# A hybrid decoder step on eight cores: transfers reordered, a recurrence flag folded into its carry, two weight splits moved

### What does this kernel compute?

```python
h = rmsnorm(x, norm_g)
z = h @ w_in
qa, ka, va, ga, xb, gb, qc, fc, ic, gc = split_columns(z)
o_a = combine_by_denominator(branches).reshape(bsz, s, A_WIDTH) * jax.nn.silu(ga)   # windowed attention
xc = causal_conv(x_pad, conv_w, conv_b)
hb, h_last = rg_lru(xc, h0, w_a, b_a, w_x, b_x, lam)                                # h[t] = a[t] h[t-1] + u[t]
o_b = hb * jax.nn.silu(gb)
oc, s_fin = hgrn2(q, 1.0 - g, v, jnp.log(g), s0)                                    # gated linear recurrence
y = x + concatenate([o_a, o_b, o_c]) @ w_out
```

### What does the change do?

Five edits. (1) SP's loads of x tiles leave the step `X3`, except for the first two, and become steps `LX` at the fifth event of a visit. (2) The first two loads of stored halves (`L` of visits 8 and 9) move from after events 49 and 55 to after events 34 and 44. (3) The steps `s1` and the steps `s5` of the sample's cache come ahead of the other steps of their event (`front` before `post`), so ahead of that event's evacuation and of its weight step. (4) Splits 34 and 35 move from after events 100 and 102 to after 102 and 104. (5) In `l5` the flag multiplies the carry as it is stored (with the flag of the next group), the sample's 8 columns are scanned apart, from the sample's start state, and one copy with a stride writes both last columns.

```diff
-    post, E = defaultdict(list), len(ev)
+    front, post, E = defaultdict(list), defaultdict(list), len(ev)
...
-            post[max(last, pO + 2 + 6 * (v - own_visit))].append(("L", v))
+            at = {1: pO - 7, 2: pO + 3}.get(v - own_visit, pO + 2 + 6 * (v - own_visit))
+            post[max(last, at)].append(("L", v))
...
             post[e0 + at_k[k] - early].append(step)
+        post[e0 + 4] += [("LX", s), ("LX", s + 1)]
...
-        post[max(users[i - SLOTS]) + max(0, 2 * (i - NW) + 5)].append(("W", i))
+        post[max(users[i - SLOTS]) + max(0, 2 * (i - NW) + 7) * (i >= NW - 2)].append(("W", i))
...
-        post[pO + 4 + k] += [("s1", k)]
+        front[pO + 4 + k] += [("s1", k)]
...
-        post[pO + 12 + r] += [("s5", r)]
+        front[pO + 12 + r] += [("s5", r)]
...
-        steps += post[i]
+        steps += front[i] + post[i]
...
-            elif k == "X3":
+            elif k == "LX" or k == "X3" and s[1] < 2:
                 load_x(s[1] + XR)
...
-                link(TT(r_[:, 0:1], r_[:, 0:1], pc(PFLAG, g), ALU.mult))
+                first = 0.0 if g == 0 else l_last[:, c:c + 1]
                 if own:
-                    link(STT(out=i_[:, OWN:OWN + 1], in0=r_[:, OWN:OWN + 1], scalar=pc(PH0, c), in1=i_[:, OWN:OWN + 1], op0=ALU.mult, op1=ALU.add))
-                    link(V.memset(r_[:, OWN:OWN + 1], 0.0))
-                first = 0.0 if g == 0 else l_last[:, c:c + 1]
-                link(V.tensor_tensor_scan(l_h[:, 0:n], r_[:, 0:n], i_[:, 0:n], first, ALU.mult, ALU.add))
+                    V.tensor_tensor_scan(l_h[:, OWN:NO], r_[:, OWN:NO], i_[:, OWN:NO], pc(PH0, c), ALU.mult, ALU.add)
+                link(V.tensor_tensor_scan(l_h[:, 0:OWN], r_[:, 0:OWN], i_[:, 0:OWN], first, ALU.mult, ALU.add))
                 if own:
-                    V.tensor_copy(small[:, c, 6:7], l_h[:, OWN - 1:OWN])
-                    V.tensor_copy(small[:, c, 7:8], l_h[:, NO - 1:NO])
+                    V.tensor_copy(small[:, c, 6:8], l_h[:, OWN - 1:NO:NT])
                     dve.wait_ge(S["gated"], 15)
                     TT(mix[:, 3 + c, :], mix[:, 3 + c, :], l_h[:], ALU.mult).then_inc(S["l_scan"], 1)
                 else:
-                    V.tensor_copy(l_last[:, c:c + 1], l_h[:, OWN - 1:OWN]).then_inc(S["l_scan"], 1)
+                    TT(l_last[:, c:c + 1], l_h[:, OWN - 1:OWN], pc(PFLAG, g + 1), ALU.mult).then_inc(S["l_scan"], 1)
```

### What does the profiler show before the change?

One profiled execution on the slowest core, in us unless ns is written; L12 is line 12 of the kernel. 1 busy time (PEld: TensorE's weight loads), 2 busy tenths in 40 slices (PEclk: granted clock), 3 DMA queues, 4 the chain that ended last, 5 costly groups with the idle time before them and its releaser, 6 DMA issues.

```text
span 747.3 us, 16896 instructions; the slowest of 8 cores (741.5 to 747.3 us)
## 1 busy us (share of the span) xinstructions
PE 698.9 (94%) x5240; PEld 652.4 (87%) x5240; DVE 446.6 (60%) x1049; ACT 368.9 (49%) x805; POOL 178.4 (24%) x213
## 2 busy tenths in 40 slices
PE   1899989999999899999999999879999999999995
PEld 1899989998798899888898898678999999998995
DVE  6655645544463245655557457776867767689734
ACT  5433433434362165365556656755545545457532
POOL 0021422210002100000000003144533435358430
PEclk9999999999998799999999999998999999999999
DMA  7457894374776714505321501438130321302202
GB/s 221 148 190 253 272 306 173 134 208 148 226 230 197 203 37 135 152 28 147 73 102 30 162 22 57 131 105 271 55 114 22 135 82 55 114 23 86 87 1 80
DMA packets 38549, 97.44 MB, mean 130 GB/s; under 512 B 15464, under 2 KB 23936, under 8 KB 33200
## 3 DMA queue, kind: packets, MB, share of 16 engines
q1 hardware_dynamic: 38464, 96.37, 41.6%
HBM read 73.47 MB, written 23.28 MB: 129 GB/s over the span
## 4 chain that ended last, share of the span: by engine, by line
PE 75%; DMA 9%; DVE 7%; issue 3%; ACT 2%; POOL 1%; SPq 1%; DVEq 0%; ACTq 0%; POOLq 0%
PE z L1389 19%; PE z L1390 17%; PE z L1391 17%; PE g L1419 3%; PE g L1449 3%; PE sc L1531 2%; DMA d_v<-v_st 2%; PE sc L1476 2%; PE o L1553 2%; DMA x_raw<-x 2%; DMA s_kv<-vc 2%; PE g L1543 1%; PE sc L1460 1%; DVE x_raw L1089 1%; DMA d_lo<-h_lo 1%
## 5 line engine op out<-in xcount | busy, mean ns | idle before, releaser
L1389 PE MATMUL z<-h_hi,w_hi 128*128 128x256 f32 (+1 forms) x942 | 281.6, 299 | 9.2 <-DVE h_lo L1095 6.8
L1390 PE MATMUL z<-h_lo,w_hi 128*128 128x256 f32 (+1 forms) x942 | 271.8, 288 | 0.0
L1391 PE MATMUL z<-h_hi,w_lo 128*128 128x256 f32 (+1 forms) x942 | 271.4, 288 | 0.0
L1389 PEld LDWEIGHTS z<-h_hi,w_hi 128*128 128x128 f32 x942 | 184.7, 196 | 17.5 <-issue 14.2
L1390 PEld LDWEIGHTS z<-h_lo,w_hi 128*128 128x128 f32 x942 | 185.0, 196 | 0.2
L1391 PEld LDWEIGHTS z<-h_hi,w_lo 128*128 128x128 f32 x942 | 184.6, 196 | 0.0
L1389 PE MATMUL z<-w_hi,h_hi 128*128 128x384 f32 (+1 forms) x272 | 94.6, 348 | 0.0
L1391 PE MATMUL z<-w_hi,h_lo 128*128 128x384 f32 (+1 forms) x272 | 91.5, 336 | 0.0
L1390 PE MATMUL z<-w_lo,h_hi 128*128 128x384 f32 (+1 forms) x272 | 91.5, 336 | 0.0
L774 POOL TENSOR_TENSOR l_i<-l_i,l_sq 128x256 f32<-128x256 f32 (+1 forms) x24 | 18.6, 794 | 189.8 <-DVE l_sq L1280 189.8
L763 POOL TENSOR_TENSOR h_lo<-x_raw,h_hi 128x1024 fp32r<-128x1024 f32 (+1 forms) x14 | 34.0, 2428 | 116.4 <-ACT h_hi L853 116.4
(11 more groups left out here) (276 smaller groups left out, 1215.6 us busy)
## 6 DMA issues: line engine op xcount, KB each, us to landing
h_hi<-d_hi SPq DMA_DIRECT2D x13, 1024.0 KB, 7.7
h_lo<-d_lo SPq DMA_DIRECT2D x13, 1024.0 KB, 10.2
w_big<-w SPq DMA_DIRECT2D x22, 512.0 KB, 6.2
x_raw<-x SPq DMA_DIRECT2D x15, 512.0 KB, 5.6
d_hi<-h_hi SPq DMA_DIRECT2D x7, 1024.0 KB, 6.4
d_lo<-h_lo SPq DMA_DIRECT2D x7, 1024.0 KB, 10.4
wo_raw<-wo SPq DMA_DIRECT2D x9, 512.0 KB, 4.0
d_v<-v_st SPq DMA_DIRECT2D x16, 192.0 KB
```

What stands on the lines that cost most here:

```text
L1389: mm(dst, a_hi, b_hi, start=start, stop=False)
L1390: mm(dst, a_hi, b_lo, start=False, stop=False)
L1391: return mm(dst, a_lo, b_hi, start=False, stop=stop)
```

### How long did it take before?

| | us |
|---|---|
| median of 3 runs | 746.95 (746.82 to 747.58) |
| the profiled execution, its own time | 748.84 |
| its span, slowest core (core 3) | 747.3 |
| TensorE busy, core 3 | 698.9 (94%) |
| VectorE, ScalarE, POOL busy, core 3 | 446.6, 368.9, 178.4 |

### What was predicted before the run?

TensorE, busy 698.9 of 747.3 us, was the bound; only waits and half clock could return. Terms 3.9 + 10.6 − 2.0 + 2.0 + 1.95 = 16.45 gave 730.5 after run adjustment, forecast 731.0 us (chance 0.50), range 726.5 to 737.

### What happened to the run time?

Run time went down by 1.4%.

The changed kernel takes 735.98 us (median of 4 runs, 735.61 to 738.37) against 747.27 for the kernel before on the same chip (746.82 to 748.17, 4 runs): ratio 0.9857, 95% interval 0.9839 to 0.9875. That is 11.3 us faster; 16 were forecast. The profiled execution took 735.61. Its slowest core is now core 0 (span 734.1); core 3, which was slowest before, has 733.1.

What follows compares the result with a forecast made beforehand.

Steps and rivals of the forecast that it cites:

- K pieces late by 6 us: Rival, sample attention: the pair's 7.7 us price falls in full, with 3 us of half clock; 736 us, chance 0.12.
- x loads: First pass: loads behind the stores remove a 2.4 us row-sum wait and 1.5 of half clock; gain 3.9 us.
- V pieces: Sample attention: V cache pieces no longer late, removing waits and half clock; 10.1 to 11.1 us possible, 10.6 taken.
- pair ahead of the K piece: Second 2 MB h pair, moved to event 44 right ahead of the first K piece, delays it; loss 2.0 us.
- recurrence: Second pass's last recurrence tile: two products off the chain give 0.8 us, less half clock 1.2; gain 2.0.
- third pass start: Two own tiles shortened, 1.3 us, and split 34 off VectorE's path, TensorE's 0.8 wait covered; together 1.95 us.
- I take 3.0 instead of 1.0, a loss of 2.0.: K piece wait behind the moved pair: anywhere from 0 to some 6 us, taken as 3.0 against 1.0 before.
- the prediction's own price: The 2 MB h pair holds the transfer queue 7.7 us, from landing times of a V piece and the pair.
- this argument for core 1 alone: Core 1 gains about 1.9 more at V, lacks half clock elsewhere and a K wait; ends up to 1 us behind core 3.
- The rival in which the loads become the bound: First pass: x loads landing some 21 us after issue delay ScalarE's square, five times 3.9; about 750 us, chance 0.03.
- The price that it named for split 35: Third pass start: split 35 ends only just ahead of its product; without cover TensorE waits up to 1 us.
- the signs listed at its end: Right: also K wait 1 to 4 us; wrong: longer K wait with low clock, x_raw idleness, V waits, last-split wait.

Runs made afterwards that it cites:

- the square: Four kernels, slowest spans: cache pieces ahead of weight step, pair after event 44 734.3 us, after 55 729.4; pieces behind, 736.7 and 740.45.
- f5: Recurrence block as before the change, on the changed kernel with the second h pair behind event 55: 734.80 us, ratio 0.9845.
- e9: Changed kernel with the second h pair issued on ScalarE's queue instead of SyncE's, at the same event 44: 736.69 us, ratio 0.9868.
- e3: Changed kernel with K and V pieces again behind their event's weight step, pair still behind event 44: span 736.7 us, ratio 0.9877.
- e4: Changed kernel with the x loads back at the third preparation step: span 736.9 us, ratio 0.9879.
- g2: The changed kernel itself, no edits, timed again on another set's chip: span 734.3 us, ratio 0.9847.

### Why was the prediction off, step by step?

The time lies inside the range and faster was right, but the likeliest case, 731.0, did not happen. What came is nearest to the rival "K pieces late by 6 us", given 0.12 and 736 us: against its undisturbed 4.85, event 48 lost 6.2 us on core 0 and 6.0 on core 3. That the measured 735.98 meets the rival's 736 so closely is in part luck: its wait of 6 us came as 3.6 and 4.3, with low clock for the rest, and only 2.2 of the 5.0 us above the forecast come from the sum.

By core 3, from its events in the two profiles:

| term | forecast | measured |
|---|---|---|
| x loads (15, 22) | 3.9 | 4.5 |
| V pieces (57, 58) | 10.6 | 10.8 |
| pair ahead of the K piece (48) | −2.0 | −4.9 |
| recurrence (99) | 2.0 | 2.4 |
| third pass start (103 to 106) | 1.95 | 1.5 |
| sum | 16.45 | 14.3 |

Core 3's span fell by 14.2 (747.3 to 733.1). The start is not in these terms: the first event ends between 22.3 and 26.3 us, by core and run, in all profiles, before included. On core 3 the first six events took 0.65 us longer after the change, and events outside the table gave as much back.

- **The step that failed: "I take 3.0 instead of 1.0, a loss of 2.0."** The loss in event 48 was 4.9 us on core 3 and 6.2 on core 0. The wait itself, bounded between 0 and 6 and put in the middle, was 4.3 us on core 3 and 3.6 on core 0. The low clock behind it, 1.65 us more on core 3 (10.81 for the event, less 4.85 undisturbed, less 4.31 of wait) and 2.6 on core 0, was not in the sum at all, though the prediction's first paragraph had shown that a wait costs more than itself. The trace of before could have said more about the wait. Its window of 183 to 200 us on core 3 (below) has a DMA share of 0.82, so 17 us hold 3.1 of idle time, against the 7.7 that the pair needs by the prediction's own price. The 4.6 left over are near the 4.3 measured. On core 0 the share before was 0.77 for 180 to 197 us, which leaves 3.8, against 3.6 measured. This is an estimate made after the result; no further placement has tested it.

```profile
183.00:200.00 17.00, 16.19 (x114) 13.52 (x112) 9.54 (x23) 7.91 (x17) 0.00 (x0) 1.00 0.82 230
```

- **The slowest core changed.** Core 0 had no K wait before and so lost more there (4.85 to 11.04 us) and had less to win elsewhere (its x term is 1.7); its span fell by 7.4 only, and in the profiled execution it sets the time now, 1.0 above core 3. The prediction had this argument for core 1 alone. In the three other runs after the change cores 1, 4 and 0 were the slowest, so which core pays most changes from run to run.
- **The 1.9 us** by which the profiled execution of before lay above the median were taken off the forecast. The one after lies 0.4 below its median. So the 5.0 us between 731.0 and 735.98 are 2.2 of the sum (16.45 less 14.3), 1.0 of the other core, 2.3 of this shift, less the 0.5 that the forecast had added for core 1.
- **V pieces:** right in size, but the reason had one cause too many. "Moved ahead of the weight load ..., and the pair is gone": either suffices to about 1 us, as the square shows, and the pair's move was not needed.
- **x loads:** right to 0.6 us, 0.5 of which is event 15, which the forecast had no term for. The rival in which the loads become the bound did not come: with 17.9 and 18.9 us to land they stood below the 21 that it wanted, not by much.
- **Recurrence:** right. On core 0, at full clock in that window before and after, event 99 fell from 7.79 to 6.93 us, near the 0.8 taken for the chain; on core 3 the clock makes it 2.4. The two sizes that had no row were close: a scan of 8 columns takes 0.23 us (0.2 was taken), and own tiles follow each other every 1.45 us.
- **Third pass:** the part in own tiles came (f5: 1.7 us), the 0.65 left of the 1.95 for split 34 did not. Cores 0 and 3 still have the wait of 0.8; on cores 1 and 2 event 103 is about 1 us shorter than on these, and event 105 about 1 us longer, so nothing is won. The moved POOL half now meets VectorE's scan. The prediction named exactly this catching for the flag product and did not ask what POOL's half of split 34 would run into. The price that it named for split 35 showed on two cores: TensorE waits for its low half, 0.5 us on core 6 (below) and 0.4 on core 7. The half clock stayed, as forecast: a mean of 0.85 over 23 us is 6.9 us at the lower level, and 0.74 over 13 us was 6.8 before. The Trainium skill's rule (SBUF — State Buffer, "SBUF: two separate sides"), that VectorE instructions with two SBUF inputs take turns with GpSimd's, agrees with the 1.85 us row.

```profile
PE z L1388 <- DVE w_lo L1102: 0.5, 1, 0.5
```

Of the signs listed at its end, those for a right forecast came (no late x_sum wait, none on V, clock 1.00 from 225 to 255 us, the wait of 3.2 at 2.1), and with them three of those for a wrong one: the clock down behind the K wait, ScalarE idle on x_raw (1.21 us, at no cost to TensorE), and on cores 6 and 7 the wait on the last split.

### What carries over to other kernels?

Moving a big transfer out of one tight place can put it into another: price it at the DMA engines' busy share of its new place, with the low clock behind any wait that it makes, on every core and not only on today's slowest. When two edits aim at one wait, make the square: here one of them did all the work and the other cost 4.9 us. A moved instruction can hold up what it comes to run beside: here POOL's half of a split stretched a VectorE scan from 0.71 to 1.85 us.

### What was not expected of the hardware?

A second issuing queue gave no relief once the 16 engines were 96 and 97% busy (e9, cores 3 and 0, 187 to 200 us). And the K wait was not spread at random: of the neighbours 0 and 1, 2 and 3, and so on, the core that ended event 47 later, each counted from its own first instruction, had the longer event 48 in 14 of 14 pairs (after with 8 cores, e9 with 8, e3, e4 and g2 with cores 0 to 3), by 0.8 to 4.9 us. The six pairs of cores 4 to 7 in e3, e4 and g2 agree. So within a pair the price falls on the core that is behind already. Why is open; no run here separates a cause.
